# Own rows' squares in a decoder layer: eight products on TensorE, or a tree of additions on GpSimd and one product

**Trace summary.** How to read it: one execution, slowest core, us unless ns; L and a number is a source line. 1 busy time by engine, 2 the same in 40 slices (tenths; PEclk the granted TensorE clock), 3 DMA queues, 4 the chain that set the end, 5 groups by cost and what they waited for, 6 DMA issues and landing times.

```text
span 412.3 us, 6797 instructions; the slowest of 8 cores (393.3 to 412.3 us)
## 1 busy us (share of the span) xinstructions
PE 375.6 (91%) x2618; PEld 356.4 (86%) x2618; DVE 276.3 (67%) x479; ACT 204.1 (49%) x389; POOL 240.2 (58%) x236
## 2 busy tenths in 40 slices
PE   0896999299699999999999999999999999999990
PEld 0684997299699898899999999999999999999980
DVE  2678889899957464564767877877878775432204
ACT  2684445428862713235745654556555656443410
POOL 0236004259599269303668987797998976545502
PEclk9999999788778567588888889999999999999996
DMA  8996400046411111045444554555555555556303
GB/s 158 319 334 210 151 2 0 3 126 168 149 57 56 44 18 39 2 130 176 156 152 154 165 180 166 176 182 179 178 174 189 172 185 182 176 183 187 95 2 104
DMA packets 18534, 56.50 MB, mean 137 GB/s; under 512 B 3904, under 2 KB 4928, under 8 KB 18368
## 3 DMA queue, kind: packets, MB, share of 16 engines
q1 hardware_dynamic: 16480, 55.32, 41.7%
q10 hardware_dynamic: 2016, 0.68, 1.3%
HBM read 54.29 MB, written 1.70 MB: 136 GB/s over the span
## 4 chain that ended last, share of the span: by engine, by line
PE 74%; DVE 14%; DMA 4%; ACT 2%; issue 2%; SPq 2%; DVEq 1%
PE ps L469 74%; DMA x<-in_x_win 4%; DVE late L393 3%; DVE w_both L332 2%; DVE wv_lo L332 1%; DVE g_t L1275 1%; DVE hu L1188 1%; DVE hlow L1165 1%; SPq L439 1%; ACT qg L882 1%; SPq L432 0%; DVE qg L1270 0%; DVE x L1508 0%; DVE qg L1273 0%; SPq L438 0%
## 5 line engine op out<-in xcount | busy, mean ns | idle before, releaser
L469 PE MATMUL ps<-h_hi,w_both 128*128 128x262 f32 (+1 forms) x896 | 176.7, 299 | 7.4 <-issue 4.1
L469 PEld LDWEIGHTS ps<-h_hi,w_both 128*128 128x128 f32 x896 | 151.3, 206 | 7.9 <-issue 7.8
L332 POOL TENSOR_TENSOR w_both<-w_raw,w_both 128x1024 fp32r<-128x1024 f32 x46 | 111.9, 2439 | 73.3 <-ACT w_both L315 73.2
L469 PE MATMUL ps<-h_lo,w_both 128*128 128x262 f32 (+1 forms) x448 | 133.8, 299 | 0.0
L315 ACT CAST w_both<-w_raw 128x1024 fp32r<-128x1024 f32 x86 | 89.0, 1040 | 27.7 <-DMA w_raw<-in_weights 27.7
L469 PEld LDWEIGHTS ps<-h_lo,w_both 128*128 128x128 f32 x448 | 92.0, 205 | 0.0
L332 DVE TENSOR_TENSOR w_both<-w_raw,w_both 128x1024 fp32r<-128x1024 f32 x40 | 56.4, 1410 | 31.6 <-ACT w_both L315 31.6
L469 PE MATMUL ps<-act_hi,w_both 128*128 128x262 f32 x352 | 64.4, 284 | 0.0
L469 PEld LDWEIGHTS ps<-act_hi,w_both 128*128 128x128 f32 x352 | 54.7, 189 | 0.0
L469 PE MATMUL ps<-act_lo,w_both 128*128 128x262 f32 x176 | 50.0, 284 | 0.0
L1624 POOL TENSOR_TENSOR act_f<-conv,b_main 128x262 f32<-128x262 f32 x22 | 33.2, 1509 | 18.5 <-ACT conv L1073 18.5
(11 more groups left out here) (242 smaller groups left out, 601.9 us busy)
## 6 DMA issues: line engine op xcount, KB each, us to landing
w_raw<-in_weights SPq DMA_DIRECT2D x94, 512.0 KB, 4.6
x<-in_x_win SPq DMA_DIRECT2D x1, 1112.0 KB, 15.9
h_tok<-in_xh SPq DMA_DIRECT2D x2, 512.0 KB, 12.1
out_y<-x SPq DMA_DIRECT2D x2, 393.0 KB, 3.9
h_raw<-in_xh_t SPq DMA_DIRECT2D x1, 512.0 KB, 3.9
w_raw<-in_xh_t SPq DMA_DIRECT2D x1, 512.0 KB, 14.0
tab<-in_tables SPq DMA_DIRECT2D x1, 512.0 KB, 10.3
tab<-in_tables SPq DMA_DIRECT2D x1, 337.5 KB, 14.3
```

The lines of the kernel that those rows point to most:

```text
L332: v.tensor_tensor(unit_lo(u), unit_raw(u), unit_hi(u).bitcast(F32), ALU.subtract).then_inc(done, 1)
L469: return nc.tensor.matmul(out, lhs, rhs, start=first, stop=last)
```

**Starting point.**

- time, median of 3 runs: 405.02 us (404.55 to 406.74)
- profiled execution: span of its slowest core: 412.3 us (cores from 393.3 to 412.3)
- core 3 (the profiled one): span, mean granted TensorE clock: 412.3 us, 0.890
- core 6: span, mean granted TensorE clock: 394.0 us, 0.956
- TensorE busy: 375.6 us (91%)
- VectorE busy: 276.3 us (67%)
- GpSimd busy: 240.2 us (58%)
- ScalarE busy: 204.1 us (49%)
- 27 to 60 us: TensorE busy: 29.9 of 33 us
- 60 to 90 us: TensorE, VectorE busy: 22.7, 27.6 of 30 us
- 110 to 412 us: TensorE busy: 290.2 of 302 us

**Reference program.**

```python
def rmsnorm(x, g):
    xf = x.astype(jnp.float32)
    y = xf * lax.rsqrt(jnp.mean(xf * xf, axis=-1, keepdims=True) + EPS)
    return (y * g.astype(jnp.float32)).astype(x.dtype)

def trunk_layer(x, ...):
    h = rmsnorm(x, n1)
    z = h @ w_in
    y_pool, pool_new = pool_mix(z[..., :D_POOL], ...)
    y_rec, S_new = hgrn2_mix(z[..., D_POOL:], ...)     # gates f, values i, queries q, output gate
    x = x + jnp.concatenate([y_pool, y_rec], axis=-1) @ w_out
    y_ffn, conv_new = conv_ffn(rmsnorm(x, n2), ...)
    return x + y_ffn, pool_new, S_new, conv_new
```

**Change tried.** GpSimd adds the eight tiles of squares in a tree (eight tiles to four, four to two, two to one, each step waiting for the one before) between its residuals of units 5 and 7. TensorE makes one product of the sum with the matrix of ones, in the place behind the first history tile's values instead of ahead of them.

```diff
--- before.py
+++ after.py
@@ -279,7 +279,7 @@
         down_done, x2_ready, sq2_ready, stat2_done, y_ready, x2_scaled = (
             sem("down_done"), sem("x2_ready"), sem("sq2_ready"), sem("stat2_done"), sem("y_ready"), sem("x2_scaled"))
         stored, kept, second_loaded = sem("stored"), sem("kept"), sem("second_loaded")
-        stat2_log = sem("stat2_log")
+        stat2_log, sq0_summed = sem("stat2_log"), sem("sq0_summed")
         masks_loaded, sq1_summed, sq2_summed, y_pool, vals_small = (
             sem("masks_loaded"), sem("sq1_summed"), sem("sq2_summed"), sem("y_pool"), sem("vals_small"))
 
@@ -541,12 +541,10 @@
             history_gates(0, fast, 0)
             history_gates(1, fast, 1)
 
+            history_values(0, fast, 0)
             pe.wait_ge(tab_loaded, 16)
-            pe.wait_ge(sq_ready, 1)
-            for k in range(KD):
-                last = mm(ps[:, B_STAT, 0:WIN], ones, sq[:, k, :], k == 0, k == KD - 1)
-            last.then_inc(stat_done, 1)
-            history_values(0, fast, 0)
+            pe.wait_ge(sq0_summed, 3)
+            mm(ps[:, B_STAT, 0:WIN], ones, sq_sum[:, :], True, True).then_inc(stat_done, 1)
             history_decays(0, fast, 0)
             history_values(1, fast, 1)
             pe.wait_ge(h_ready, 2)
@@ -1528,7 +1526,14 @@
             own.mark(G.tensor_tensor(nlb[:, :], hl1[:, :], hl1[:, :], ALU.subtract))
             own.settle()
             G.tensor_scalar(nlb[:, :], nlb[:, :], -1.0, None, ALU.add).then_inc(nlb_ready, 1)
-            lo(5, 7)
+            lo(5)
+            pool.wait_ge(sq_ready, 1)
+            G.tensor_tensor(sq[:, 0:4, :], sq[:, 0:4, :], sq[:, 4:8, :], ALU.add).then_inc(sq0_summed, 1)
+            pool.wait_ge(sq0_summed, 1)
+            G.tensor_tensor(sq[:, 0:2, :], sq[:, 0:2, :], sq[:, 2:4, :], ALU.add).then_inc(sq0_summed, 1)
+            pool.wait_ge(sq0_summed, 2)
+            G.tensor_tensor(sq_sum[:, :], sq[:, 0, :], sq[:, 1, :], ALU.add).then_inc(sq0_summed, 1)
+            lo(7)
 
             pool.wait_ge(fast["lf"], 1)
             G.tensor_copy(hacc[:, :], hlow[:, :]).then_inc(fast["acc"], 1)
```

**Estimate beforehand.** The prediction took a chain of waits, with no engine full, to set the time: the variance 6.0 us later, less at most 0.66 us of slack, gave 405.0 + 5.4 = 410.4 us, between 407.2 and 412.2.

**After the run.** New time over old: 1.0232, so slower.

The changed kernel takes 414.17 us (median of 4 runs, 412.83 to 416.68) against 404.78 us: a ratio of 1.0232, with a 95% interval from 1.0201 to 1.0263, or 9.4 us. The prediction had the direction right and the size wrong: 5.4 us more, and a range that ended at 412.2 us.

The account below looks back on a forecast made before the run.

Parts of the forecast that it names:

- a slack that it took off: Between the low parts' end and TensorE's first product on them: at most 0.66 us of the delay is absorbed.
- The eight products were not on the path, so that taking them away saves nothing.: TensorE, products of squares: 3.4 us of work saved buys nothing, since TensorE stood idle for residuals anyway.
- The additions at the pace of GpSimd's residuals, 5.0 us.: GpSimd, between residuals of units 5 and 7: additions over 1,946 columns at the residuals' pace last 5.0 us.
- The prediction's other case: GpSimd's additions run twice as fast while VectorE stands idle: 408 us; no chance of its own given.
- Six products of unit 7 in 1.4 us and the product of the sum in 0.5.: TensorE, behind unit 7's residual: six products take 1.4 us and one product of squares 0.5, before the variance.
- VectorE, in order, passes on nearly all.: VectorE, from the variance on: taking instructions in order, it passes on nearly all of the 6.0 us delay.
- The way to the other side: a higher granted clock gives the time back.: Whole span: two hundredths more clock give 404.9 us; chances 0.04 faster, 0.09 within half a per cent.
- What was laid to the tree.: GpSimd's additions between residuals of units 5 and 7 delay the variance, 42.9 instead of 36.92: 6.0 us later.

**Why the prediction was wrong in size.**

The main cause is that the variance, which waited for nothing before, now waits for its statistic: VectorE stands idle for 8.2 us ahead of it (core 3), and it starts 7.9 us later on average over eight cores. The one product now stands behind the first history tile's values, so TensorE has to make all of them first, and these wait for the last residuals of the values' weights (the low parts of units 5 to 7, which GpSimd and VectorE make); before the change the eight products were done 5 to 6 us before VectorE came to read them. This place alone is enough for most of the loss. With the product there and no tree at all (one product of one tile's squares) the kernel took 410.6 us against 403.3, a ratio of 1.0167 (1.0126 to 1.0208) where the whole change has 1.0232, and the variance came 4.9 us later. The tree between the residuals of units 5 and 7 adds the other 3.0 us at the variance and about 0.6% of the time: with the same tree behind both residuals the ratio was 1.0174 (1.0141 to 1.0207).

The two costs overlap and can't simply be added. With the product back in its old place and the tree left between the residuals the ratio was still 1.0148 (1.0035 to 1.0261), since TensorE then waited 11.9 us for the sum (core 3) and made all of the values behind it.

The prediction had a rise of 5.4 us (its rounded terms add up to 5.2, a difference without weight) where 9.4 were measured. Of the 4.0 us that it lacked, 0.8 are the way to the variance at the full clock, mostly the additions, 1.0 is the lower clock (the mean over eight cores), 0.7 is a slack that it took off and that wasn't there, and 1.5 have no place.

- **The eight products were not on the path, so that taking them away saves nothing.** Right as far as it goes, and too little. They kept off the path of the variance, and they also filled TensorE's time between the gates and the residual of unit 5. Without them the engine was busy for 2.1 of the 7 us from 27 to 34 us instead of 5.9 (core 3), stood idle for 3.4 us at a stretch, and its granted clock fell from 1.00 to 0.50. The Trainium skill, in "TensorE: Matmul & The Clock Gate", Part 1, describes such a gate: the throttled clock is the default, and activity releases it. The trace agrees: 0.50 in the 12 us behind the pause, 1.00 again from 47 us on, when the products had run without a gap for a while. The clock fell on three of eight cores before the change too, at unit 6's products, but the variance did not wait for those then.
- **The additions at the pace of GpSimd's residuals, 5.0 us.** Nearly: 5.7 us from the end of one residual to the start of the next. The prediction's other case, additions twice as fast beside an idle VectorE, did not come: in no kernel did the three together take less than 4.6 us. The second addition took 2.23 us beside VectorE's residual of unit 6, and 1.36 us where VectorE was idle (the tree behind both residuals).
- **Six products of unit 7 in 1.4 us and the product of the sum in 0.5.** This is the step that failed, the term that was mis-sized most: it took the full clock for granted. On five of eight cores they took 2.7 us and 0.8 to 1.1 us, at the lower clock. Counted from the start of unit 5's residual, the variance came at 13.0 us on the cores with the full clock and at 14.4 to 14.7 on the others, against 6.3 before the change: 6.7 us later at the full clock, where the prediction had 6.0, and 8.2 to 8.5 at the lower one.
- **VectorE, in order, passes on nearly all.** Right, and more than it reckoned: the mean delay is 7.9 us at the variance and 7.9 us at the decay differences some 50 us later, so the 0.7 us that it took off as slack (from the end of the low parts to TensorE's first product on them) was not given back. In between, TensorE waits 1.9 to 2.4 us for the low parts ahead of the own rows' gates, where it had not waited; on four cores its clock fell during those gates, and from their first product to VectorE's taking the history state it was 8.5 us instead of 6.9. Only one core of eight paid neither there nor at unit 7.
- **The way to the other side: a higher granted clock gives the time back.** The reverse happened at the place of the change, and the mean clock over the span was no higher: 0.928 to 0.948 on the eight cores, against 0.943 to 0.966 on cores 0, 1, 6 and 7 of the profiled execution before. That rival was read off two cores' mean clocks over the whole span, which say nothing about what a pause does to the products next to it.
- **What was laid to the tree.** The prediction put the delay down to the additions between two residuals and took the product's new place for a detail. Its own figures held a price for the place: the twelve products of units 6 and 7 ended near 39.9 us, so that a product of 0.5 us behind them brings the variance to about 40.5 us instead of 36.92, an estimate of 3.6 us without any addition. With no tree the variance came at 9.9 us behind the start of unit 5's residual on the four cores that kept the clock for the last units, against 6.3 before: 3.6 us. Put ahead of the residual of unit 5, the tree won nothing back (1.0249, 1.0181 to 1.0317); with the product also in its old place the ratio was 1.0082 (1.0000 to 1.0165). Eight unread products in the emptied place did not help either (1.0203, 1.0116 to 1.0291): the clock stayed up there and fell later, by unit 7.

The mean delay of 7.9 us at 100 us leaves 1.5 of the 9.4 us without a place. The rest of the span took 305.6 to 313.3 us on the eight cores of the changed kernel, and 304.2 to 310.2 us on cores 0, 1, 6 and 7 of the profiled execution before; these ranges overlap by more than 1.5 us, so where it went stays open. A kernel that keeps TensorE's clock up through all of the history values was not tried.

**What to carry to other kernels.**

Before moving a small product to where its input is sure to be ready, look at what its reader waits for now and what it will wait for then: a statistic that lay ready for 5 to 6 us was put behind a row of products that wait for three engines. Idle time of TensorE that "costs nothing" can have a price at what follows it: here 1.4 to 1.7 us at the variance on the cores whose clock had fallen. That products off the path are worth keeping for it is not shown: eight put into the gap won nothing, as the chain then waited longer at the next gaps. For additions on GpSimd, read the pace beside what VectorE does at the same time, and put the instruction that others wait for ahead of them: that was worth about 0.6% here.

**What the hardware showed.**

An instruction of VectorE with two inputs of 128x4 elements took 1.7 to 2.5 us, and one of that size with a single input 1.2 to 1.3 us, instead of 0.16 and 0.17, when GpSimd's additions over 1,112 and 556 columns ran beside it; each ended together with one of these additions. VectorE's residual over 1,024 columns took 3.4 to 3.6 us instead of 1.23 when it began shortly behind the start of an instruction of GpSimd: on core 3 of the changed kernel that instruction, the first addition, ended at 36.56 us and the residual at 37.66. It goes the other way round too. The addition that follows on GpSimd while the residual still runs is longer: the second one, 2.23 us instead of 1.36, in the changed kernel, and the first one, 3.55 instead of 2.58, with both residuals ahead of the tree, while the first addition of the changed kernel, under way when the residual began, took 2.73. Read together, the times look as if the two engines took turns. The Trainium skill states in "GPSIMD Engine Reference", section "8. Key points", that the engine shares its SBUF interfaces with VectorE and contends with VectorE's instructions in a two-port mode or with two SBUF inputs. The traces agree for the small instruction and the residual with two inputs (1.7 to 2.5 us instead of 0.16, and 3.4 to 3.6 instead of 1.23); in which mode the small instruction with one input ran, they don't show.

TensorE's granted clock fell at different points. On core 3 of the changed kernel it was within a pause of 3.4 us (0.75 from 33.0 to 33.5 us, 0.50 behind it). On core 0 of the kernel with eight further products it was at the end of six products between a pause of 2.2 us and one of 2.6 (1.00 up to 37.9 us, 0.50 from 38.2 us on). On core 6 of the kernel before it was about where the products began again after a pause of 1.9 us (1.00 from 34.2 to 34.6 us, 0.55 from 34.6 to 37.0). Which cores fell, and at which pause, differed from core to core within one execution.
